# Hybrid decoder layer on 8 cores: the recurrence placed ahead of the attention, with two top-k searches inside it and the query projection moved into the attention

### What does this kernel compute?

```python
D_MODEL, BATCH, SEQ = 2048, 2, 4096
HGRN_HEADS, ATTN_HEADS, IDX_HEADS, IDX_DIM, DSA_TOPK = 8, 8, 16, 64, 256   # head dims 128

def hybrid_mixer(xn, w_in, ...):
    (hq, hf, hi, hg, aq, ak, av, iq, ik, iw) = jnp.split(xn @ w_in, SPLIT_POINTS, axis=-1)
    y_h = hgrn2_group(hq, hf, hi, hg, lb, hgrn_onorm)                  # gated recurrence
    y_a = dsa_group(aq, ak, av, iq, ik, iw, attn_qnorm, attn_knorm)
    return jnp.concatenate([y_h, y_a], axis=-1) @ w_out

def dsa_group(...):
    q = rms_norm(q, qnorm); k = rms_norm(k, knorm)
    def block(bi):                                                       # a block of queries
        logits = jnp.einsum('bthd,bsd->bths', qib, k_idx)                # index scores, 16 heads
        idx_score = jnp.einsum('bth,bths->bts', wb, jax.nn.relu(logits))
        idx_score = jnp.where(visible[None], idx_score, -jnp.inf)
        _, sel = lax.top_k(idx_score, 256)                               # the 256 best keys
        s = einsum(q, k[sel]) * scale
        return softmax(s) @ v[sel]

h = x + hybrid_mixer(rms_norm(x), ...)
h = h + memory_cross_attention(rms_norm(h), rms_norm(mem), ...)
h = h + relu(rms_norm(h) @ w_up)**2 @ w_down
```

### What was edited?

The stages run in the order front, recurrence, pairs, tail. In the front stage every second relu of tile 7's scores is a VectorE instruction, and the query projection is gone. Tile 6's search begins in the front stage and goes on in the recurrence in pieces of a quarter row; tile 7's scores are stored to DRAM, read back in the recurrence and searched there in pieces. The masks go through DRAM to the pairs stage. The pairs stage gets a ninth slot per block of four rows' tiles, in which it projects the two heads' queries of one tile. Of the output projections that filled the recurrence's end, two run at the end of the pairs stage. The forget, query and gate weights of the recurrence's second half go into the buffers of the first half. The diff is cut; the body of the pairs stage is mostly moved text.

```diff
+    sum7s = din("sum7s", [128, T], F32, "Internal")
+    maskTs = din("maskTs", [128, 84 * 128], BF16, "Internal")
+    masks = din("masks", [2, 128, T], BF16, "Internal")
...
+    L6 = [(6, "count", it, q) for it in range(NBIS) for q in range(4)] + [(6, "mask", 0, q) for q in range(4)]
+    L7 = [(7, k, 0, q) for k in ("max", "min") for q in range(4)] + [(7, "count", it, q) for it in range(NBIS) for q in range(4)] + [
+        (7, "mask", 0, q) for q in range(4)]
+    LATE = L6 + L7
+    L_INC = [{"count": 4 if q == 3 else 1, "mask": 1, "max": 2 if q == 3 else 1, "min": 7 if q == 3 else 1}[k] for _, k, _, q in LATE]
+    L_AT = [sum(L_INC[:k]) for k in range(len(L_INC) + 1)]
+    L6_DONE, L7_DONE = L_AT[len(L6)], L_AT[-1]
...
+    def dve_late(k, late, part, junk, stored):
+
+        t, kind, it, q = LATE[k]
+        a, z, w, nk, n0 = acc[0], bst[t % 2], bhw[t % 2], 128 * NKB[t], L_AT[k]
+        wd = nk // 4
+        seg = slice(q * wd, (q + 1) * wd)
+        if n0:
+            dve.wait_ge(late, n0)
+        if k == len(L6):
+            dve.wait_ge(sum7_in, 16)
+            dve.wait_ge(stored, 32)
+        if kind in ("max", "min"):
+            op = ALU.max if kind == "max" else ALU.min
+            dve.tensor_reduce(out=part[:, q:q + 1], in_=a[:, seg], axis=AX.X, op=op).then_inc(late, 1)
+            if q == 3:
+                dve.wait_ge(late, n0 + 1)
...
+        elif kind == "count":
+            dve.tensor_scalar(out=junk[:, 0:wd], in0=a[:, seg], scalar1=z[:, 2:3], scalar2=None, op0=ALU.is_ge, op1=ALU.add,
+                              accum_out=part[:, q:q + 1]).then_inc(late, 1)
+            if q == 3:
+                dve.wait_ge(late, n0 + 1)
+                dve.tensor_reduce(out=z[:, 3:4], in_=part[:, :], axis=AX.X, op=ALU.add).then_inc(late, 1)
+                dve.wait_ge(late, n0 + 2)
+                dve.tensor_scalar(out=z[:, 4:5], in0=z[:, 3:4], scalar1=255.5, scalar2=0.5, op0=ALU.is_ge, op1=ALU.subtract).then_inc(late, 1)
+                dve.wait_ge(late, n0 + 3)
                 dve.scalar_tensor_tensor(out=z[:, 2:3], in0=z[:, 4:5], scalar=w[:, it + 1:it + 2], in1=z[:, 2:3], op0=ALU.mult,
-                                         op1=ALU.add).then_inc(bis, 1)
+                                         op1=ALU.add).then_inc(late, 1)
         else:
-            h = k - 5 - 2 * NBIS
-            dve.tensor_scalar(out=mk[1][:, half(h)], in0=a[:, half(h)], scalar1=w[:, NBIS + 1:NBIS + 2], scalar2=z[:, 2:3],
-                              op0=ALU.add, op1=ALU.is_ge).then_inc(bis, 1)
+            out = junk[:, 0:wd] if q == 0 else Wh[4][:, :, :].rearrange("p c n -> p (c n)")[:, seg]
+            dve.tensor_scalar(out=out, in0=a[:, seg], scalar1=w[:, NBIS + 1:NBIS + 2], scalar2=z[:, 2:3],
+                              op0=ALU.add, op1=ALU.is_ge).then_inc(late, 1)
...
+        by_dve = [units[n // 16][0] == 7 and n % 2 == 1 for n in range(N)]
+        RELUS = [(sum(by_dve[:n + 1]), n + 1 - sum(by_dve[:n + 1])) for n in range(N)]
...
+                if i == 4:
+                    wload(Wh[1][:, :, :], w_in, C_HI, 512, h_w[1])
+            pool.wait_ge(pj_pe, PPOS["I", 7, 7] + 1)
+            wload(Wh[0][:, :, :], w_in, C_HF, 512, h_w[0])
+            pool.wait_ge(tp_pe, TPOS["M", 5, 2] + 1)
+            wload(Wh[2][:, :, :], w_in, C_HQ, 512, h_w[2])
+            pool.wait_ge(sum7_out, 64)
+            wload(Wh[3][:, :, :], w_in, C_HG, 512, h_w[3])
...
+            sp.wait_ge(tp_dve, TPOS["M", 5, 2] + 1)
+            sp.dma_start(out=maskTs, in_=maskT[:, :, :].rearrange("p k t -> p (k t)")).then_inc(mask_out, 16)
+            for k in range(u0[7], u0[8]):
+                i, c0, wd = units[k]
+                sp.wait_ge(acc_act, k + 1)
+                sp.dma_start(out=sum7s[:, c0:c0 + wd], in_=acc[1][:, c0:c0 + wd]).then_inc(sum7_out, 16)
...
+        def pe_relu_done(n):
+
+            if by_dve[n]:
+                pe.wait_ge(relu_dve, RELUS[n][0])
+            else:
+                pe.wait_ge(relu_act, RELUS[n][1])
+
         def pe_logit(n):
             (i, c0, wd), h = units[n // 16], n % 16
             if n >= 2:
-                pe.wait_ge(relu_act, n - 1)
+                pe_relu_done(n - 2)
...
-            for j in range(18):
-                if j < 16:
-                    pe_query(j)
-                if j >= 2:
-                    pe_T(("H", j - 2, 0))
...
-                    while b >= 2 and s * cnt < NS * (o + 1):
+                    while b >= 2 and s * cnt < NS * (o + 1) and (b < 8 or s < 2):
...
-            dve.wait_ge(acc_act, len(units))
-            dve.wait_ge(tp_pe, TPOS["M", 5, 2] + 1)
-            for j in range(18):
-                if j < 16:
-                    dve_query(j)
-                if j >= 2:
-                    dve_task(("H", j - 2, 0))
-                if j < S7_FRONT:
-                    if j == 0:
-                        dve.wait_ge(bis, NB * 7)
-                    dve_search7(j, bis, NB * 7)
+                    n = ops(b)[o]
+                    if by_dve[n]:
+                        (i, c0, wd), h = units[n // 16], n % 16
+                        dve.wait_ge(lg_pe, n + 1)
+                        if h == 1 and c0 == 0:
+                            dve.wait_ge(prep, NBIS + 3 + 3 * i + 3)
+                        dve.tensor_scalar(out=R[n % 4][:, 0:wd], in0=LG[n % 2][:, 0:wd], scalar1=absw[:, i, h:h + 1], scalar2=0.0,
+                                          op0=ALU.mult, op1=ALU.max).then_inc(relu_dve, 1)
...
+        barrier([(s, 128) for s in xr_out] + [(mask_out, 16), (sum7_out, 64)])
         es.close()
 
     stage_front()
 
-
-    h_w = [wsem(f"hg_w{i}") for i in range(6)]
-    o_w = [wsem(f"o_w{i}") for i in range(4)]
-    x_w = [wsem(f"x_w{i}") for i in range(4)]
-
-
-    def stage_pairs():
-
-
+    def stage_hgrn():
...
-    def stage_pairs():
...
-                at.setdefault(8 * P + 10 + q * 8 // cnt, []).append(n)
...
-        SLOTS = 8 * (8 * NP) + 16
-        kT_slot = {8 * B + 9: B for B in range(8 * NP)}
-        yT_slot = {8 * P + 23: P for P in range(8 * NP - 1)}
-        yT_slot[SLOTS - 1] = 8 * NP - 1
-        M_slot = {x: (6, g) for x, g in zip((1, 3, 5, 7), range(4))} | {x: (7, g) for x, g in zip((42, 44, 46, 50), range(4))}
...
-    stage_pairs()
-    es_att.close()
...
+        PIECES = {n: range(10 * n, min(10 * n + 10, len(L6))) for n in range(6)}
+        PIECES.update({n: range(len(L6) + 10 * (n - 8), min(len(L6) + 10 * (n - 8) + 10, len(LATE))) for n in range(8, 15)})
...
+                if n == 7:
+                    store_mask(6)
+                    sp.wait_ge(mask_st, 32)
+                    sp.dma_start(out=acc[0][:, :], in_=sum7s).then_inc(sum7_in, 16)
+                if n == 15:
+                    store_mask(7)
...
-                if n == NI:
-                    pe.wait_ge(y_first, 16)
-                    pe.wait_ge(v_dve, 2 * NI)
-                    pe.wait_ge(v_act, 2 * NI)
-                    pe.wait_ge(sig, 4 * NI)
-                    pe.wait_ge(silu_g, NI)
-                    for k, bank in enumerate((VP, FP, GP)):
-                        if k < 2:
-                            pe.wait_ge(o_w[k], 16)
-                        proj(bank[:, :], lambda c: Wh[5][:, c, (k // 2) * 128:(k // 2 + 1) * 128], lambda c: Wh[k % 2][:, c, :]).then_inc(out_pe, 1)
...
                     dve_kk(n, 0)
                     dve_v(n, 1)
+                    dve_pieces(n, 0, 2)
                     dve_kk(n, 1)
                 if n:
                     dve.wait_ge(kT_pe, 2 * n)
                     dve.wait_ge(uo_pe, n - 1)
                     dve.tensor_copy(out=ktok[:, 2:4, :, :], in_=pt[1][:, :].rearrange("p (h j q) -> p h j q", h=2, j=4)).then_inc(kT_dve, 1)
                 if n < NI:
+                    dve_pieces(n, 2, 6)
                     dve_kk(n, 2)
                 if n:
                     dve_prefix(n - 1)
                 if n < NI:
                     dve_v(n, 3)
+                    dve_pieces(n, 6, 7)
                     dve_kk(n, 3)
                 if n:
                     dve_own(n - 1)
+                if n < NI:
+                    dve_pieces(n, 7, 8)
+                if n:
                     dve_y(n - 1)
                 if n < NI:
...
                 if n == 7:
+                    for j in H4:
+                        pool.wait_ge(f_pe, 4 * n + j + 1)
+                        wload(WF[:, :, j * 128:(j + 1) * 128], w_in, C_HF + 512 + j * 128, 128, h_wf[j])
                     pool.wait_ge(q_pe, 8)
-                    wload(WQ[1][:, :, :], w_in, C_HQ + 512, 512, SQ[1])
+                    wload(WQ[:, :, :], w_in, C_HQ + 512, 512, SQ)
                     pool.wait_ge(g_pe, 8)
-                    wload(WG[1][:, :, :], w_in, C_HG + 512, 512, SG[1])
+                    wload(WG[:, :, :], w_in, C_HG + 512, 512, SG)
+                if n == 9:
+                    load_pair_kv(0)
+                if n == 15:
+                    pool.wait_ge(mask_st, 64)
```

(163 more changed lines are left out.)

679 lines of the change are left out of this document (338 added, 341 removed).

### What did one profiled run look like?

The page is one execution under the profiler, slowest core; times in us unless marked ns, Lnnn a source line. Parts: engine busy times, 40 slices in busy tenths (PEclk is TensorE's granted clock), DMA queues, the critical chain, the costliest instruction groups (busy, mean ns, idle before and its releaser), DMA issues.

```text
span 3192.1 us, 53272 instructions; the slowest of 8 cores (3171.2 to 3192.1 us)
## 1 busy us (share of the span) xinstructions
PE 2839.2 (89%) x17976; PEld 1472.1 (46%) x17976; DVE 1532.7 (48%) x2625; ACT 1306.1 (41%) x2913; POOL 328.5 (10%) x344
## 2 busy tenths in 40 slices
PE   2667777897999999989999999697799999999999
PEld 2444333333555555545555555243444444444444
DVE  2466788897533333334444444235523525343345
ACT  2355777853555555534444444215421121111110
POOL 2211111000000000012222222100000000000000
PEclk7798999998999999999999999899999999999999
DMA  9332221535483535344115511763255363544543
GB/s 188 108 104 87 80 80 54 119 90 123 127 172 111 156 117 136 110 98 97 57 57 109 110 57 51 196 131 67 38 80 95 53 106 53 92 67 76 83 68 118
DMA packets 174147, 312.92 MB, mean 98 GB/s; under 512 B 21440, under 2 KB 118848, under 8 KB 166976
## 3 DMA queue, kind: packets, MB, share of 16 engines
q0 software_dynamic: 113584, 118.14, 25.4%
q1 hardware_dynamic: 60304, 191.39, 18.0%
HBM read 398.27 MB, written 29.36 MB: 134 GB/s over the span
## 4 chain that ended last, share of the span: by engine, by line
PE 67%; DVE 10%; ACT 10%; issue 5%; DMA 4%; POOLq 2%; SPq 1%; DVEq 0%; ACTq 0%; another core or an unknown queue 0%; POOL 0%
PE ps L219 44%; PE ps L836 12%; PE fr_lg L526 3%; DVE A L1388 2%; ACT R L632 2%; PE fr_sm L538 2%; DVE Wh L274 2%; POOLq L96 2%; PE ps L886 2%; PE ps L873 2%; DMA X<-xnTs 1%; DMA Wh<-w_in 1%; DVE X L641 1%; ACT X L579 1%; ACT lf L1271 1%
## 5 line engine op out<-in xcount | busy, mean ns | idle before, releaser
L219 PE MATMUL ps<-Wh,Wh 128*128 128x512 bf16 x3584 | 785.1, 381 | 21.0 <-ACT sg L1292 9.4
L1982 DVE TENSOR_TENSOR hres<-ps,hres 128x512 f32<-128x512 f32 x512 | 353.1, 691 | 519.2 <-PE ps L219 459.0
L219 PEld LDWEIGHTS ps<-Wh,Wh 128*128 128x128 bf16 x3584 | 351.9, 98 | 448.6 <-issue 33.0
L836 PE MATMUL ps<-Wh,X 128*128 128x512 bf16 x2048 | 484.5, 383 | 17.1 <-DMA X<-xnTs 8.4
L1830 ACT ACTIVATE hx<-ps 128x512 f32<-128x512 f32 x128 | 76.4, 597 | 690.8 <-PE ps L219 690.8
L632 ACT ACTIVATE R<-fr_lg,absw 128x1024 bf16<-128x1024 f32 (+1 forms) x320 | 308.2, 1032 | 51.6 <-PE fr_lg L526 49.3
L219 PE MATMUL ps<-X,Wh 128*128 128x128 bf16 (+1 forms) x2048 | 291.0, 299 | 19.7 <-ACT kk L1252 19.7
L219 PE MATMUL ps<-Wh,X 128*128 128x512 bf16 x1280 | 290.8, 381 | 4.7 <-POOLq L96 4.7
L836 PEld LDWEIGHTS ps<-Wh,X 128*128 128x128 bf16 x2048 | 192.2, 98 | 212.8 <-issue 27.3
L984 DVE TENSOR_TENSOR ptm<-ptb,maskT 128x512 bf16<-128x512 bf16 x288 | 121.8, 424 | 256.0 <-ACT ptb L930 237.3
L526 PE MATMUL fr_lg<-kidxT,qz 128*128 128x512 bf16 x576 | 187.8, 400 | 56.1 <-ACT R L632 52.4
(11 more groups left out here) (228 smaller groups left out, 3108.1 us busy)
## 6 DMA issues: line engine op xcount, KB each, us to landing
X<-xnTs SPq DMA_DIRECT2D x48, 2048.0 KB, 8.5
QT<-xs SPq DMA_DIRECT2D x32, 1024.0 KB, 7.2
Wh<-w_down POOLq DMA_DIRECT2D x64, 512.0 KB, 11.2
Wh<-w_in POOLq DMA_DIRECT2D x10, 2048.0 KB, 28.6
xnTs<-xr SPq DMA_DIRECT2D x32, 512.0 KB, 8.3
Wh<-w_up POOLq DMA_DIRECT2D x8, 2048.0 KB, 23.6
Wu<-w_up POOLq DMA_DIRECT2D x8, 2048.0 KB, 23.7
xr<-xnTs SPq DMA_DIRECT2D x16, 512.0 KB, 7.3
```

The costliest lines, as they stand in the source:

```text
L219: i = pe.matmul(ps, lhs(c), rhs(c), start=(c == 0), stop=(c == n - 1))
L836: m = pe.matmul(KV[G % 2][:, :], x[:, G % 4, c, :], w[:, c, :], start=(c == 0), stop=(c == KC - 1))
L1982: dve.tensor_tensor(out=hres[:, qt, n * 512:(n + 1) * 512], in0=ps[3 + d % 3][:, :], in1=hres[:, qt, n * 512:(n + 1) * 512], op=ALU.add).t ...
```

### What were the times without the change?

| | us |
|---|---|
| time, median of 3 (range) | 3197.62 (3195.23 to 3200.31) |
| profiled execution, span of the slowest core | 3192.1 |
| spans of the eight cores | 3171.2 to 3192.1 |
| TensorE busy | 2839.2 (89%) |
| VectorE busy | 1532.7 (48%) |
| ScalarE busy | 1306.1 (41%) |
| GpSimd busy | 328.5 (10%) |

### What was predicted before the run?

The prediction took TensorE and ScalarE as close in the index stage's last part, and TensorE as 96% busy in the recurrence with VectorE at 40%. Terms: -5 -10 +10 -8 = -13 us, giving 3184 us, range 3158 to 3212.

### What happened to the run time?

The kernel now needs 1.7% more time.

| | before | after |
|---|---|---|
| time, median, us | 3197.62 | 3253.09 |
| ratio to before, 95% interval | | 1.0173 (1.0156 to 1.0190) |
| profiled execution, slowest core, us | 3192.1 | 3251.0 |
| mean of the eight cores' spans, us | 3182.8 | 3232.5 |
| VectorE busy, us | 1532.7 | 1595.1 |

The change makes the kernel 1.7% slower, about 55 us. The forecast was 13 us faster, so it missed in direction and by 69 us. In some executions of every version the cores of one die or both ran longer at a lower granted clock; ratios, profiles and core means here leave those out.

A forecast was written before the change was run, and what follows sets the result against it.

The forecast's parts named there:

- Boundaries: At the stage boundaries: recurrence's drain runs into attention with weights in place, against stores and loading at a barrier; 8 us gained.
- Queries moved: Query part of about 70 us goes; its matmuls and transposes cost about 60 us in the attention; 10 us gained.
- Relus split: Tile 7's 64 heads, end of index stage: at most 10 us to gain, two banks turning in about 1.9 us; took 5 us.
- Search in the recurrence: Recurrence: searches add 125 to 140 us to VectorE, which has room, but insertions delay the decay chain; 10 us lost.
- The way to a slower kernel: Recurrence: in-order vector pieces hold up ScalarE and so TensorE 3 us in each of 13 steps; about 3213 us; slower 0.28.

### Why was the prediction wrong?

The forecast was 3184 us, 13 us faster, with a range of 3158 to 3212 us; the kernel took 3253.09 us against 3197.62 us.

**The main cause.** Before the change, the stretch from the last scores to the attention's first projection, in which the queries were projected, took 81.8 us (core mean). The new order does not save it. 34.5 us stay as a gap between the index stage and the recurrence in which TensorE does nothing, and the recurrence and the attention together got 86.0 us longer. Three losses were shown by taking each away alone; in core means at the kernel's end they are 16 us for the relus split between two engines, 14 us for the gate weights loaded ahead of the barrier (18 us of the gap), and 28 us for the queries in the attention's ring of two PSUM banks (22 us in the stage). That is 58 us, where the mean core had lost 49.7 us. With these three undone and the early output projections moved, the ratio to the kernel before was 1.0009 (0.9966 to 1.0052). So the three are the slowdown. What the new order could be worth is not shown, since that last kernel still stood 13.7 to 17.3 us by core in the same barrier.

**Boundaries, forecast 8 us gained.** The step said that the recurrence's end would run into the attention, whose weights are in place, and that stores ahead of a barrier stand against it. It failed by the most: the stores and what GpSimd had in flight had no price, and the gap is 34.5 us. The chain shows 11.5 us for the last store of sums and then 20.6 us in which all engines wait for GpSimd's drain. GpSimd had issued a 2 MB load at 688.69 us; the load landed 20.2 us later, and the drain ended at 709.3 us. With that load issued behind the barrier the wait, 27.7 to 35.2 us by core, fell to 12.3 to 15.8 us. The stores were no second loss: with their wait gone as well, the wait was 11.6 to 16.5 us, since the load of another weight block, issued at 656 us, held the drain by then. On all eight cores of each of seven profiles the drain ended 0.3 to 0.5 us after GpSimd's last load had landed. The Trainium skill (Perfetto Trace Analysis, DMA Instruction — SWDGE (GPSIMD)) says that the profile's end of such an instruction is the end of descriptor generation and not of the data's movement. The trace agrees that it is not the data's end: the instruction shows 1.14 us, the landing took 20.2 us. Whether descriptors or data set the length of a landing no run here separates. The recurrence's end did not fill up either: TensorE was busy 5.32 of 20 us there, before the change 5.72.

**Queries moved, forecast 10 us gained.** The step took the query part as 70 us and its price in the attention as 60 us. The part was 78 us on the slowest core, from its first matmul (664.87 us) to the attention's first (742.58 us), which would have helped. The price was taken as matmuls and transposes alone: 512 matmuls at 0.107 us and some 4 us, and that work is there. Left out was that the query took a turn in the two banks of the key and value projections. The key tile ahead of the query and the one behind it share a bank, and between them lies only the query, 1.7 us of TensorE work to hide the norm of the first, where a key tile gives 3.4 us; the tile behind waited 1.41 and 0.74 us in two neighbouring blocks of the trace, and these waits sum to 19.6 us in 590 us of the stage. With 14 of 16 chunks of the query projection left out, 48 us of matmuls, the stage got 20 us longer: on one core 25 such waits rose from 17.2 to 51.5 us, and the clock fell to 0.97. With the query in another bank they went and the stage was 22 us shorter. The attention's end lost another 12.9 us in a wait for the rows of y, which also stood in no term of the sum. On the slowest core of each profile the stage went from 638.9 to 727.0 us (first key projection to the next stage's first projection), 88 us more: 59 for the queries' work, 7 for two output projections moved into it, 20 for the banks and 13 for y make 99, less 8.4 us in waits for x and a 4.7 us barrier wait that the kernel before had there, 86 in all.

**Relus split, forecast 5 us gained.** The sign was wrong: 16 us lost. A turn of two heads takes 2.13 us and not 1.9, since a vector relu of 1024 columns from PSUM takes 1.28 us and not 1.13, and hand-overs come on top; on ScalarE alone two heads take 2.02 us. And VectorE is not free when tile 7 begins: two reductions of tile 6's row (3.89 and 3.88 us) stand ahead of its first relu, a wait of 8.9 us. TensorE's waits for vector relus were 19.4 us; with every relu on ScalarE its waits for relus were 4.0 us. The Trainium skill (VectorE: DVE Perf Modes, Why PSUM operands drop a tier) says that an operand in PSUM keeps a VectorE instruction out of the two-port mode that doubles fp32 work in SBUF. The trace agrees: the mask instruction takes 1.88 us for 3072 fp32 columns from SBUF, 0.61 ns each, and the relu 1.28 us for 1024 from PSUM, 1.25 ns each. The relu had been priced from a counting pass, which runs at 1.10 ns per column, so that miss was small; the turn and the start did the rest.

**Search in the recurrence, forecast 10 us lost.** The cause was wrong, and both sizes. VectorE is busy 74 of 100 us in a typical stretch where it was 40, in all 165 us more in the recurrence where 125 to 140 us were forecast (slowest cores, 260 and 425 us). Yet TensorE's wait for ScalarE there went from 19.7 to 17.9 us, so no delay through the vector pieces can be seen. The recurrence's projections spanned 616.0 us (core mean), 6 us more than before, and the core that waited least for reloaded weights (0.7 us) took 609.1 us. So the loss is 6 us, and it is the waits for weights reloaded into buffers in use (0.7 to 11.0 us by core). This is read from traces; no run left the pieces or the reloads out.

**The way to a slower kernel** that the prediction named was vector pieces that hold up ScalarE and so TensorE by 3 us in each of 13 steps, and nothing of it happened. The drain, the banks and the start of the split had no place in the range.

Open: what is left of the gap once the gate load is gone. By the traces the load of the query weights holds it, but no run moved that load. The distance of the slowest core to the mean, 18.5 us in the profile after the change and 9.3 us before, needs no cause: in two other executions of the changed kernel it was 9.5 and 12.5 us, in 16 of the kernel before 8.8 to 30.0 us.

### What carries over to other kernels?

Before a stage of work is moved, look at what it covered. Before the change GpSimd's last loads were issued at 698.86 us and landed in 25.9 us, while the query projections ran to 740.45 us; with those gone, a load issued just ahead of a barrier stood in the open. A new user of a ring of buffers is priced by the time that it gives the one ahead to come free, not by its own length; a shorter turn can cost more. An engine that shares a latency-bound task must be free at its first turn, and the turn of its buffer must be shorter than what it replaces, all hand-overs counted.

### What did the runs show of the hardware that was not expected?

- GpSimd's drain at a barrier ended 0.3 to 0.5 us after the landing of the last 2 MB load that GpSimd had issued, on 56 cores of 56, with landings of 16.6 to 35.5 us; the issuing instruction shows 1.14 us.
- Taking 48 us of matmuls out of a stage that was 97% busy made it 20 us longer. TensorE's busy share fell to 89 to 90% and the granted clock from 1.00 to 0.97, which is a stretch with some time at the lower of the two levels, 1.2 GHz.
- VectorE took 34 us more of each 100 us in the recurrence, in pieces of 1.1 to 1.3 us between its own work, with no added wait on TensorE.
